# Streaming encoder step on one core: loops written out, and decode attention with 32 array columns per head instead of block-diagonal tiles of 128

### What is the reference?

```python
N_XHEADS, XHEAD_DIM, N_MEM, DEC_BATCH, DEC_SEQ = 4, 256, 256, 8, 16
...
def cross_attend(h, k, v, wq, wo):
    bsz, L, _ = h.shape
    q = (h @ wq).reshape(bsz, L, N_XHEADS, XHEAD_DIM)
    s = jnp.einsum('blhd,bmhd->bhlm', q, k.astype(q.dtype)).astype(jnp.float32) * (XHEAD_DIM ** -0.5)
    pr = jax.nn.softmax(s, axis=-1).astype(h.dtype)
    o = jnp.einsum('bhlm,bmhd->blhd', pr, v.astype(h.dtype)).reshape(bsz, L, D_MODEL)
    return o @ wo
```

### What does the change do?

The loops are written out in Python, so that every wait has a constant and every address is fixed; `Turns` and the tables of growth per turn go. In the decode attention a head of a sample gets 32 stationary columns (16 of queries or probabilities and 16 more, whose results nothing reads) and writes the 32 partitions that begin at 32 times its head; a sample has 256 columns of the bank. So both samples together fill 128 partitions x 512 columns, where they filled 128 x 256. The number of score and output matmuls stays. Maximum, copy-out and placing go over 512 columns, exponential and scaling are two of 256; transposes of probabilities and of output become four each. GpSimd zeroes 512 columns once a layer and only counts a semaphore where it zeroed `pblk`. In the last layer's last four updates the split is left out, and so are SyncE's two last loads.

```diff
-        qblk, pblk = Mf[:, 0:2176], Mf[:, 2176:4352]
+        qcol = Mf[:, 0:512].rearrange("p (c e s) -> p c e s", c=2, s=32)
+        pcol = Mf[:, 512:1024].rearrange("p (b m s) -> p b m s", b=2, m=2)
...
-            with c.loop(0, DEPTH, GROW_LAYER) as l:
+            for l in range(0, DEPTH):
...
-                nc.gpsimd.memset(qblk, 0.0).then_inc(S["dec_zeroed"], 1)
+                nc.gpsimd.memset(Mf[:, 0:512], 0.0).then_inc(S["dec_zeroed"], 1)
...
-                nc.gpsimd.memset(pblk, 0.0).then_inc(S["dec_zeroed"], 1)
+                pool.sem_inc(S["kv_clear"], 1)
...
-            def update(m, h, gcol=None):
+            def update(m, h, gcol=None, more=True):
...
-                split(h + 4)
+                if more:
+                    split(h + 4)
...
                 def exps():
                     c.take("nmax_dec")
-                    c.own()
-                    nc.scalar.activation(p_dec, bank(SCORE_SLOT, 0, 0, 256), ACT.Exp, bias=small[:, 40:41], scale=1.0 / 16,
-                                         accum_out=small[:, 41:42]).then_inc(S["dec_exp"], 1)
-                    c.did("dec_exp")
+                    for b in range(2):
+                        c.own()
+                        last = "dec_exp" if b else "a_step"
+                        nc.scalar.activation(p_dec[:, b, :], bank(SCORE_SLOT, 0, b * 256, (b + 1) * 256), ACT.Exp,
+                                             bias=small[:, 40 + b:41 + b], scale=1.0 / 16,
+                                             accum_out=small[:, 42 + b:43 + b]).then_inc(S[last], 1)
+                        c.did(last)
...
-                    nc.vector.tensor_reduce(small[:, 43:44], bank(SCORE_SLOT, 0, 0, 256), axis=AX.X, op=ALU.max).then_inc(s, 1)
+                    nc.vector.tensor_reduce(small[:, 46:48], two(bank(SCORE_SLOT, 0)), axis=AX.X, op=ALU.max).then_inc(s, 1)
...
-                    for i in range(2):
-                        s = step("p_placed" if i else "v_step")
-                        nc.vector.tensor_copy(diag(pblk, i), bank(SCORE_SLOT, 1, i * P, (i + 1) * P)
-                                              .rearrange("p (e t) -> p e t", e=8)).then_inc(s, 1)
+                    s = step("p_placed")
+                    nc.vector.tensor_copy(Mf[:, 512:1024], bank(SCORE_SLOT, 1)).then_inc(s, 1)
...
-                    nc.vector.tensor_copy(o_dec, bank(OUT_SLOT, 1, 0, 256)).then_inc(s, 1)
+                    nc.vector.tensor_copy(o_dec, bank(OUT_SLOT, 1)).then_inc(s, 1)
...
                 def score(j):
                     c.take("k_copied")
-                    for k in range(4):
-                        f = (j % 2) * 4 + k
-                        e = (j // 2) * 4 + f // 2
-                        blk = (f % 2) * 1024 + e * P
-                        last = mm(bank(SCORE_SLOT, 0, 0, 256), qblk[:, blk:blk + P], k_dec[j % 2][:, k * 256:(k + 1) * 256],
-                                  start=(j == 0 and k == 0), stop=(j == 3 and k == 3))
+                    b, half = j // 2, j % 2
+                    for hd in range(NH):
+                        last = mm(bank(SCORE_SLOT, 0, b * 256, (b + 1) * 256)[hd * 32:(hd + 1) * 32],
+                                  qcol[:, half, b * NH + hd, :], k_dec[half][:, hd * 256:(hd + 1) * 256],
+                                  start=(half == 0), stop=(half == 1))
...
-                    for m in range(2):
-                        last = turn(bank(SCORE_SLOT, 1, m * P, (m + 1) * P), p_dec[:, m * P:(m + 1) * P])
+                    for i in range(4):
+                        last = turn(bank(SCORE_SLOT, 1, i * P, (i + 1) * P), p_dec[:, i // 2, (i % 2) * P:(i % 2 + 1) * P])
...
-                        for hd in range(NH):
-                            e = b * NH + hd
-                            for m in range(2):
-                                last = mm(bank(OUT_SLOT, 1, 0, 256), pblk[:, m * 1024 + e * P:m * 1024 + (e + 1) * P],
+                        for m in range(2):
+                            for hd in range(NH):
+                                last = mm(bank(OUT_SLOT, 1, b * 256, (b + 1) * 256)[hd * 32:(hd + 1) * 32],
+                                          pcol[:, b, m, hd * 32:(hd + 1) * 32],
                                           raw[:, b, m * D + hd * 256:m * D + (hd + 1) * 256],
-                                          start=(e == 0 and m == 0), stop=(e == 7 and m == 1))
+                                          start=(m == 0), stop=(m == 1))
```

More of the change, by code:

```diff
@@ L327, in ffn_loads @@
                 for g, (k, g0) in enumerate(zip(GROUPS, GSTART)):
-                    with c.loop(1 if w == 0 and g == 0 else 0, k // 2, GROW_BLOCKS) as i:
+                    for i in range(1 if w == 0 and g == 0 else 0, k // 2):
                         for u in range(2):
@@ L338, in matrix_loads @@
             def matrix_loads(l, m, pairs):
-                with c.loop(0, pairs, GROW_BLOCKS) as i:
+                for i in range(0, pairs):
                     for u in range(2):
@@ L367, in _ @@
                     cached(cache_k, l, 2 + u, u)
-                with c.loop(0, 2, GROW_PAIR) as n:
+                for n in range(0, 2):
                     for u in range(2):
@@ L558, in ffn @@
                         n, h = n - 1, h + 4
-                    with c.loop(0, n, GROW_IN) as i:
+                    for i in range(0, n):
                         gate_up(lambda e: i * 2 + (2 * (g == 0) + e), h, False)
@@ L562, in ffn @@
                     if g < 2:
-                        with c.loop(0, 2, GROW_OUT) as i:
+                        for i in range(0, 2):
                             for m in range(4):
@@ L567, in ffn @@
                         for m in range(KC):
-                            update(m, h + m, (G_MIX, G_NEXT)[w])
+                            update(m, h + m, (G_MIX, G_NEXT)[w], not (last and m >= 4))
                     h += KC
-            with c.loop(0, DEPTH, GROW_LAYER) as l:
+            for l in range(0, DEPTH):
                 c.own()
@@ L706, in _ @@
                 exps()
-                with c.loop(0, 3, GROW_PAIR) as n:
+                for n in range(0, 3):
                     copy_keys(False)
@@ L877, in ffn @@
                         for m in range(KC):
-                            update(m, n + m, h + m, 0.5, (G_MIX, G_NEXT)[w])
+                            update(m, n + m, h + m, 0.5, (G_MIX, G_NEXT)[w], not (last and m >= 4))
                     h += KC
-            with c.loop(0, DEPTH, GROW_LAYER) as l:
+            for l in range(0, DEPTH):
                 s = step()
@@ L1284, in ffn @@
                         n, it, h = n + 4, it - 1, h + 4
-                    with c.loop(0, it, GROW_OUT) as i:
+                    for i in range(0, it):
                         four(n, h, X)
```

114 lines of the change are left out of this document (35 added, 79 removed).

### Where does the old version spend its time?

The page is one execution under the profiler, slowest core; times in us unless marked ns, Lnnn a source line. Parts: engine busy times, 40 slices in busy tenths (PEclk is TensorE's granted clock), DMA queues, the critical chain, the costliest instruction groups (busy, mean ns, idle before and its releaser), DMA issues.

```text
span 2850.0 us, 48123 instructions
## 1 busy us (share of the span) xinstructions
PE 2774.1 (97%) x18715; PEld 2739.0 (96%) x18715; DVE 1293.9 (45%) x1513; ACT 814.7 (29%) x965; POOL 64.4 (2%) x117
## 2 busy tenths in 40 slices
PE   7999999999998999999999999999999899999998
PEld 7999999999987999999999999999999789999998
DVE  6333335755541533333554333367555334434336
ACT  4212223223352321222332121242235423212123
POOL 0000000110000000000000000001001000000000
PEclk9999999999999999999999999999999999999999
DMA  4222222222435222222222222222124442222222
GB/s 140 83 74 74 74 70 78 64 76 73 132 123 176 75 74 74 74 77 75 71 83 74 74 74 81 68 73 79 60 75 148 158 137 82 74 74 74 74 67 89
DMA packets 213555, 247.50 MB, mean 87 GB/s; under 512 B 5943, under 2 KB 202259, under 8 KB 213411
## 3 DMA queue, kind: packets, MB, share of 16 engines
q1 hardware_dynamic: 207360, 236.47, 25.4%
q0 software_dynamic: 3728, 5.35, 0.6%
q10 hardware_dynamic: 2322, 3.77, 0.4%
HBM read 238.12 MB, written 7.44 MB: 86 GB/s over the span
## 4 chain that ended last, share of the span: by engine, by line
PE 90%; DVE 5%; ACT 2%; issue 1%; DMA 1%; DVEq 0%; ACTq 0%; SPq 0%
PE psum L1202 85%; PE psum L1439 2%; PE psum L1459 1%; PE psum L1231 1%; DVE W L745 1%; DMA raw<-in_cache_mem_k 1%; DVE Mf L932 1%; ACT W L456 0%; PE psum L1226 0%; DVE Mf L776 0%; DVE sqsum L771 0%; ACT X L619 0%; ACT H L488 0%; DVE X L1102 0%; DVE H L1106 0%
## 5 line engine op out<-in xcount | busy, mean ns | idle before, releaser
L1202 PE MATMUL psum<-X,W 128*128 128x320 f32 x10752 | 1593.1, 311 | 15.6 <-DVE stage L960 9.6
L1202 PEld LDWEIGHTS psum<-X,W 128*128 128x128 f32 x10752 | 1585.3, 189 | 18.3 <-issue 17.0
L1202 PE MATMUL psum<-H,W 128*128 128x320 f32 x5760 | 848.8, 310 | 5.0 <-DVE H L1145 2.8
L1202 PEld LDWEIGHTS psum<-H,W 128*128 128x128 f32 x5760 | 845.5, 188 | 6.1 <-DVE H L1145 3.2
L745 DVE TENSOR_TENSOR W<-raw,W 128x1024 fp32r<-128x1024 f32 x388 | 475.5, 1226 | 305.8 <-ACT W L456 289.6
L456 ACT ACTIVATE W<-raw 128x1024 fp32r<-128x1024 f32 x388 | 411.6, 1061 | 451.3 <-DVE xT L855 369.7
L776 DVE TENSOR_TENSOR Mf<-psum,rstd 128x640 f32<-128x640 f32 x216 | 178.1, 825 | 473.0 <-PE psum L1202 462.9
L488 ACT ACTIVATE H<-Mf 128x640 f32 (+1 forms) x104 | 76.9, 739 | 617.9 <-DVE Mf L846 481.7
L855 DVE SCALAR_TENSOR_TENSOR xT<-psum,xT 128x640 f32<-128x640 f32 (+1 forms) x128 | 105.6, 825 | 297.6 <-PE psum L1202 295.6
L535 ACT ACTIVATE Mf<-Mf 128x640 f32<-128x640 f32 x88 | 65.0, 738 | 399.3 <-DVE Mf L776 396.9
L781 DVE TENSOR_TENSOR H<-Mf,H 128x640 f32 (+1 forms) x120 | 99.0, 825 | 144.8 <-ACT H L488 131.5
(11 more groups left out here) (118 smaller groups left out, 766.3 us busy)
## 6 DMA issues: line engine op xcount, KB each, us to landing
raw<-in_ffn_w_in SPq DMA_DIRECT2D x90, 1024.0 KB, 5.1
raw<-in_ffn_w_out SPq DMA_DIRECT2D x32, 1024.0 KB, 5.1
raw<-in_mix_w_in SPq DMA_DIRECT2D x16, 1024.0 KB, 5.3
raw<-in_xattn_wkv SPq DMA_DIRECT2D x16, 1024.0 KB, 5.4
raw<-in_cache_mem_k SPq DMA_DIRECT2D x16, 1024.0 KB, 4.9
raw<-in_cache_mem_v SPq DMA_DIRECT2D x16, 1024.0 KB, 4.9
raw<-in_ffn_w_out SPq DMA_DIRECT2D x16, 768.0 KB, 4.4
raw<-in_mix_w_out SPq DMA_DIRECT2D x8, 1024.0 KB, 5.0
```

The source lines that it names most:

```text
L1202: last = mm(out, lhs(a, o), rhs(b, o), start=(k == 0 and n == 0), stop=(k == K - 1 and n == 2))
```

### What were the times without the change?

| | |
|---|---|
| median of 3 runs | 2853.78 us (2850.85 to 2854.37) |
| span of the profiled execution, first to last instruction | 2850.0 us |
| time given for the profiled execution besides its span | none; the median lies 3.8 us above this span |
| TensorE busy | 2774.1 us, 97%, 18715 matmul records |
| VectorE busy | 1293.9 us, 45% |
| ScalarE busy | 814.7 us, 29% |
| GpSimd busy | 64.4 us, 2% |
| moved by DMA | 247.5 MB, mean 87 GB/s |
| instruction fetches | 145 transfers, 1.9 MB |
| mean granted TensorE clock | 0.992 of full |

### What was expected?

The prediction took TensorE, 97% busy, to bound the kernel. Decode attention at -30.4 us and loops at -3.8 summed to -34.2, taking the 2850.0 span to 2815.8; with 3.8 for the median, forecast 2820, range 2802 to 2861.

### Did it help?

The edit saved 1.6% of the run time.

The changed kernel takes 2807.47 us (median of 4 runs, 2806.74 to 2807.81), the kernel before 2854.07 beside it: ratio 0.9839, 95% interval 0.9827 to 0.9850. The forecast was 2820, range 2802 to 2861, and faster with 0.70. Its profiled execution took 2807.61 us with a span of 2805.5, against a span of 2850.0: 44.5 us to be found.

A forecast was written before the change was run, and what follows sets the result against it.

The forecast's parts named there:

- two abreast: Decode scores and outputs: neighbouring heads overlap so four heads take 5 slots, not 8; -4.08 us a pair; chance 0.45.
- all four abreast: Rival, decode scores and outputs: four heads run at once, about -26 us a layer, 2798 to 2805; chance 0.12.
- the clock falls: Rival, decode stage: idle before keys lowers TensorE's clock, +9 to +16 us, 2829 to 2836; chance 0.13.
- What bounds the kernel: Whole kernel: TensorE, 97% busy; in decode attention a shorter score or output moves the next load forward; 117 us at most.
- How far the matmuls overlap: Decode scores and outputs: one head's second record runs beside the next head's first; eight matmuls take 9 slots, not 16.
- Does a load end last: Decode pair: loads of values and next keys stay hidden behind TensorE, keys 1 with 0.7 us to spare.
- Last handover and last output: End of a layer's decode stage: second half -0.6 us, additions in the handover +0.83, last output -3.15.
- Softmax, wider copies: Decode softmax and copy-out: maximum +0.27 us, exponential +0.60, on the path only after the first pair; wider copy-out +0.27.
- Changing widths: Decode stage: alternating full-width transposes with 32-column matmuls costs 0.08 us at some 5 changes a pair, 1.6 a layer.
- Loops: Edge between the layers: writing loops out removes the 2.22 us gap and slow 48 matmuls behind it, -3.8 us in all.
- Full latency each: Rival, decode scores and outputs: weight loads not hidden, each of 512 records costs 0.38 us, +84, about 2920; chance 0.05.
- Removed splits and zeroing: Last layer's four weight splits and GpSimd's zeroings: nobody waits for them, so nothing gained; the splits at most 0.2 us.

The follow-up runs named there:

- head-by-head kernel: Changed kernel with the output's matmuls ordered so that both memory halves of one head precede the next head; 2808.02 us, one run.
- same-columns kernel: Changed kernel with all four heads writing the same 32 partitions, each matmul its own accumulation group; 2858.35 us, one run.
- columns alone: Kernel before with only the 32-column decode attention, all loops kept; 2812.32 us, ratio 0.9858.
- the ring: Changed kernel with a third buffer for cached keys and values in freed scratch, 16 loads a layer going round three; 2791.91 us, ratio 0.9777.

### Why was the prediction right, and where its working was wrong?

The sign, the place and the range were right, the mechanism of the forecast case was not. The likeliest case, two abreast, did not happen; the rival "all four abreast" (0.12) did, together with "the clock falls" (0.13), which was priced only against two abreast. Four abreast alone had 2798 to 2805; that 2807.5 came out is this gain less what the clock and a late load took back. That the forecast of 2820 is no further off owes something to luck: an overlap put too small stood against losses that it left out.

- **What bounds the kernel**: right. The stage was TensorE's, and a shorter score or output moved the next loads forward (the turn fell from 20.17 to 13.75 us).
- **How far the matmuls overlap**: this step failed. It said that both records of a matmul must follow each other, which is so, and then let them start in program order, 5 slots of 0.216 for four heads. The runs show 2 slots: 0.57 us for 8 records with the changes of width around them, and outputs head by head as fast. The mistake was to carry the order within one group over to the others. On paper that is -7.5 us a turn instead of -4.08; the two turns of layer 0 came to -12.2, not -8.2, those of layer 1, at a falling clock, to -8.8. The Trainium skill, "TensorE: Matmul & The Clock Gate", part 3, says both that column tiles run concurrently, which agrees (four abreast, 0.216 us for four records), and that matmuls are in strict order of the program in start and end, which the head-by-head kernel contradicts for starts (16 records, four in a row per head, in four bunches of four).
- **Does a load end last**: it was worked out for two abreast, with 0.7 us to spare, and no run had that case. With four abreast loads did end last. Rival four abreast put the turn near 13.5 us; it is 13.75 and 14.39 at full clock, 15.87 and 15.50 in layer 1. Its -26 us a layer came out as -20.6 and -20.1. The first pair's second keys came 2.66 and 1.47 us late, which no step had looked at, and the clock took some 4 and 6 us by the estimate above.
- **The clock**: the forecast put it at nothing; the rival named idle ahead of keys. In the trace the falls come in the first section, after the idle before and behind the second sample's output, and ahead of the last output. The estimate above, some 10 us, lies in the 9 to 16 that the rival had. It was not measured: no run held the clock at full with the same bytes.
- **Last handover and last output**: forecast -0.6 + 0.83 - 3.15 = -2.9, measured -1.9 - 3.2 = -5.1 in layer 0 and -3.3 - 3.6 = -6.9 in layer 1. The last output's 3.58 us looks like the forecast 3.67 and isn't: it is four abreast at half clock, not two at full.
- **Softmax, wider copies**: right. The reduction of 512 columns takes 0.69 us, as estimated, the copy too. TensorE's wait before the second pair's scores is 1.60 us (1.00 before), ScalarE's two exponentials in front of its copy; +0.87 was forecast there.
- **Changing widths**: 0.4 us a turn taken, some 0.4 shown. The Trainium skill, "TensorEngine Tiling (Array Packing)", key properties, says that a change of mode drains TensorE; the same-columns kernel shows a cost, 0.12 to 0.15 us, just under the 0.16 us that the prediction took for a full drain.
- **Loops**: -3.8 forecast, -4.0 in the traces at the edge, -4.3 measured with an interval of -1.4 to -6.6. (The 4.4 in an expectation above came from two readings of different views.) Its two terms were not both the loop's: 2.2 us are, the 1.5 of slow clock come and go. The feed-forward's inner loops cost nothing, as said; in the decode stage computed addresses cost some 0.2 us a turn, which the prediction put at nothing.
- **Full latency each**: +84 us on the 2850 that are left after the loop's 3.8 would be 2934 or more, not "about 2920". Nothing hung on it, and it did not happen: the 32-column weight loads stayed hidden.
- **Removed splits and zeroing**: nothing, as said.

In sum: forecast -34, measured -46.6. Scores and outputs became 75 us shorter where two abreast would have given 48 (13.8 to 7.8 us a pair, 8 pairs). Of the 75, columns alone brought 41.5. Some 10 were never to be had: before, in two of three turns of a layer, the second sample's output ran beside the transfer of the next keys, and the prediction rightly counted only the first. Some 7 went into additions, as the same-columns kernel shows, 4 into the late second keys, and some 10 into the lower clock. These are estimates from rows; the rest, a few us, lies in waits for transfers and for the softmax, and these runs don't split it further.

### What carries over to other kernels?

In these runs narrow matmuls paid only when neighbours lay in different column groups; then four cost as much as one, in both orders that were tried, and the block-diagonal tile, mostly zeros, was four times too dear. Before taking such a gain, add up the loads of the stage: when TensorE's share fell from 18.5 to 9.5 us of a turn, two buffers were no longer enough, and the memory that the smaller tiles freed was best spent on a third. Count idle stretches too: after TensorE had sped up, it waited 1 to 2.5 us at a time in every turn and its clock fell now and then, which took back an estimated 10 us. Writing the loops out was worth little here, one gap of 2.2 us at the outer turn and 0.2 us per load whose address was computed on the path.

### What did the runs show of the hardware that was not expected?

- Matmuls in different column groups start independently of the order of the program: 16 records, four in a row per group, started in four bunches of four, 0.216 us apart (0.007 us within a bunch when heads alternate, 0.013 to 0.040 head by head).
- The weight load of a score or output takes 0.106 to 0.110 us with 32 fp32 columns (up to 0.178 at the lower clock), 0.185 to 0.191 with 128. Neither shows in the spacing of matmuls, 0.216 us.
- A gap of 2.15 us left the clock alone in one kernel, one of 2.22 us was followed by 48 matmuls in 8.84 us instead of 7.30 in another.
- Sixteen DMA engines moved 358 GB/s at 94% busy. A load of 1 MB lands in 4.9 us; of those that overlap another, some still do, others take 6.1 and 6.2 us in the changed kernel (issued at 825.13, 827.57 and 860.53), and in the ring up to 8.0.
